# v of the experts gathered as four slots of 32 tokens, eight turns behind u

## The diff under test

The lag of v becomes 8 turns for every tile. A gather of v now takes four slots (one per group of 32 partitions) of one group of 32 tokens, so its indices are those of u regrouped by 32x32 block copies instead of a transpose on PE. Gelu, the coefficients and Z are made for each chunk of 8 turns. Z is a product of the regrouped coefficients with four stacked 32x32 identities (`fold`); the matmul with it adds the four slots of each token. Two Z buffers alternate. v has a ring of two sets throughout. For the sample tokens the four 32-row parts of the sum are added by one more matmul with `fold` at the end. Nothing is changed in the other streams.

The diff, cut to its core:

```diff
-    RING_U, RING_V = 2, 2
+    RING_U, RING_V, CHUNK = 2, 2, 8
+    LAG, CHUNKS = CHUNK, SPAN // CHUNK
...
-    U_TURNS = lambda t: SPAN if t < LAST else NS // G
-    V_TURNS = lambda t: SPAN if t < LAST else NS // G
+    TURNS = lambda t: SPAN if t < LAST else NS // G
...
-        eid_s = sb("eid_s", [P, NS], U32)
-        eidT = [sb(f"eidT{u}", [P, P], U32) for u in range(2)]
+        eid_s, gate_s, fold = sb("eid_s", [P, NS], U32), sb("gate_s", [P, NS]), sb("fold", [P, NS])
...
-        gl_s = sb("gl_s", [NS, SLOTS])
-        Z = sb("Z", [P, 4, NS, NS])
+        eid_v, coef_v = [sb(f"eid_v{u}", [P, G, SPAN], U32) for u in range(2)], sb("coef_v", [P, G, CHUNK])
+        Z = [sb(f"Z{u}", [P, G, CHUNK, NS]) for u in range(2)]
...
-        v_late = sems("v_late0 v_late1", 0)
-
-
-        LATE = (LAST - 1) * SPAN + 12
-        v_places = [(vb[u], v_loaded[u]) for u in range(RING_V)] + [(ub[u], v_late[u]) for u in range(RING_U)]
-        v_place = lambda n: n % RING_V if n < LATE else (n - LATE) % len(v_places)
-        v_uses = lambda n: sum(v_place(k) == v_place(n) for k in range(n + 1))
+        taken = lambda t, j: slice(j * G, j * G + G)
+        slots = lambda t, j, e: slice(j * G + e, j * G + e + 1)
+        chunk = lambda j: slice(j // CHUNK * CHUNK * G, (j // CHUNK + 1) * CHUNK * G)
         with nc.Block() as block:
...
                 def rows_of_v():
                     for t in range(LAST + 1):
-                        for j in range(V_TURNS(t)):
+                        for j in range(TURNS(t)):
                             n = t * SPAN + j
-                            yield n + SPAN - 2.5
-                            if j == 0:
-                                pool.wait_ge(own.eidT_ready, t + 1)
-                            if LATE + RING_V <= n < LATE + RING_V + RING_U:
-                                pool.wait_ge(own.dotted, LAST * SPAN + U_TURNS(LAST))
-                            elif n >= LATE + RING_V:
-                                pool.wait_ge(own.v_used, n - len(v_places) + 1)
-                            elif n >= RING_V:
+                            yield n + LAG - 2.5
+                            if j == 0 and t < LAST:
+                                pool.wait_ge(own.spread, G * G * (t + 1))
+                            if n >= RING_V:
                                 pool.wait_ge(own.v_used, n - RING_V + 1)
-                            rows, loaded = v_places[v_place(n)]
                             for e in range(G):
-                                token = e * NS + j if t < LAST else e * 8 + j
-                                pool.indirect_dma_start(rows[e][:, :], None, a.peer_v,
-                                                        bass.IndirectOffsetOnAxis(ap=eidT[t % 2][:, token:token + 1], axis=0)
-                                                        ).then_inc(loaded, 16)
-
-                pool.memset(Z[:, :, :, :], 0.0).then_inc(own.zeroed, 1)
+                                at = eid_s[:, slots(t, j, e)] if t == LAST else eid_v[t % 2][:, e, j:j + 1]
+                                pool.indirect_dma_start(vb[n % RING_V][e][:, :], None, a.peer_v,
+                                                        bass.IndirectOffsetOnAxis(ap=at, axis=0)
+                                                        ).then_inc(v_loaded[n % RING_V], 16)
+
                 in_time(rows_of_u(), rows_of_v())
             @block.vector
...
@@ -2789,54 +2772,80 @@
                 def choices():
                     yield -2 * SPAN
                     dve.wait_ge(s.constants_loaded, 32 + CREDIT)
+                    for q in range(QUARTERS):
+                        rows = slice(q * NS, (q + 1) * NS)
+                        dve.tensor_copy(fold[rows, :], r.ident[rows, rows])
                     for k in range(LAST + 1):
                         yield from choose(k)
-                        if k == LAST:
-                            dve.wait_ge(s.chosen, LAST + 1 + CREDIT)
+                        dve.wait_ge(s.chosen, k + 1 + CREDIT)
+                        if k < LAST:
+                            if k > 1:
+                                dve.wait_ge(own.v_used, (k - 1) * SPAN)
+                            by_turn = eid[k % 2].rearrange("p (j s) -> p s j", s=G)
                             for q in range(QUARTERS):
-                                dve.tensor_copy(eid_s[q * NS:(q + 1) * NS, :], eid[k % 2][0:NS, q * NS:(q + 1) * NS]).then_inc(own.eid_s_ready, 1)
-                        yield k * SPAN + 0.14
-                        dve.wait_ge(own.eid_turned, k + 1)
-                        if k > 1:
-                            dve.wait_ge(own.v_used, (k - 1) * SPAN)
-                        dve.tensor_copy(eidT[k % 2][:, :], pe_t).then_inc(own.eidT_ready, 1)
+                                for e in range(QUARTERS):
+                                    dve.tensor_copy(eid_v[k % 2][q * NS:(q + 1) * NS, e, :], by_turn[e * NS:(e + 1) * NS, q, :]).then_inc(own.spread, 1)
+                        else:
+                            for q in range(QUARTERS):
+                                rows, cols = slice(q * NS, (q + 1) * NS), slice(q * NS, (q + 1) * NS)
+                                dve.tensor_copy(eid_s[rows, :], eid[k % 2][0:NS, cols]).then_inc(own.sample_spread, 1)
+                                dve.tensor_copy(gate_s[rows, :], gate[k % 2].rearrange("p h k -> p (h k)")[0:NS, cols]).then_inc(own.sample_spread, 1)
                 def dots():
                     for t in range(LAST + 1):
-                        for j in range(U_TURNS(t)):
+                        for j in range(TURNS(t)):
                             n = t * SPAN + j
                             yield n + 0.2
                             if j == 0:
                                 dve.wait_ge(own.x_copied, t + 1)
-                                if t:
-                                    dve.wait_ge(own.gelu_ready, t)
...
+                                                               accum_out=act_in[:, slots(t, j, e)])
                             ins.then_inc(own.dotted, 1)
-                        yield n + 0.32
-                        dve.wait_ge(own.gelu_ready, t + 1)
-                        if t:
-                            dve.wait_ge(own.coef_turned, t)
-                        gates = gate[t % 2][:, :, :].rearrange("p h k -> p (h k)")
-                        if t < LAST:
-                            dve.tensor_tensor(coef[:, :], gl[:, :], gates, ALU.mult).then_inc(own.coef_ready, 1)
-                        else:
-                            for q in range(QUARTERS):
-                                dve.tensor_copy(gl_s[:, q * NS:(q + 1) * NS], gl[q * NS:(q + 1) * NS, 0:NS]).then_inc(own.gl_s_ready, 1)
-                            dve.wait_ge(own.gl_s_ready, QUARTERS)
-                            dve.tensor_tensor(coef[0:NS, :], gl_s[:, :], gates[0:NS, :], ALU.mult).then_inc(own.coef_ready, 1)
+
+                def coefficients():
+                    for t in range(LAST + 1):
+                        gates = gate_s if t == LAST else gate[t % 2].rearrange("p h k -> p (h k)")
+                        for j in range(0, TURNS(t), CHUNK):
+                            m_, cols = (t * SPAN + j) // CHUNK, chunk(j)
+                            yield t * SPAN + j + CHUNK - 0.15
+                            if j == 0:
+                                dve.wait_ge(s.chosen, t + 1 + CREDIT)
+                                if t == LAST:
+                                    dve.wait_ge(own.sample_spread, 2 * QUARTERS)
+                            dve.wait_ge(own.gelu_ready, m_ + 1)
+                            dve.tensor_tensor(coef[:, cols], gl[:, cols], gates[:, cols], ALU.mult).then_inc(own.coef_ready, 1)
+                            dve.wait_ge(own.coef_ready, m_ + 1)
+                            by_turn = coef[:, cols].rearrange("p (j s) -> p s j", s=G)
+                            if t < LAST:
+                                for q in range(QUARTERS):
+                                    for e in range(QUARTERS):
+                                        dve.tensor_copy(coef_v[q * NS:(q + 1) * NS, e, :], by_turn[e * NS:(e + 1) * NS, q, :]).then_inc(own.coef_spread, 1)
+                                dve.wait_ge(own.coef_spread, G * G * (m_ + 1))
+                                by_turn = coef_v[:, :, :]
+                            if m_ > 1:
+                                dve.wait_ge(own.v_used, (m_ - 1) * CHUNK)
+                            shape = [P, G, CHUNK, NS]
+                            dve.tensor_tensor(Z[m_ % 2][:, :, :, :], by_turn.unsqueeze(3).broadcast_to(shape),
+                                              fold[:, :].unsqueeze(1).unsqueeze(1).broadcast_to(shape), ALU.mult).then_inc(own.Z_ready, 1)
                 def results():
                     for t in range(LAST + 1):
-                        at = t * SPAN + SPAN + V_TURNS(t) - 0.1
```

(124 more changed lines are left out.)

2 lines of the change are left out of this document (removed).

## What the kernel has to compute

```python
def block(xb):                                    # 128 tokens
    ...
    best, j = lax.top_k(cand, PEER_TOPK)
    eidx = jnp.take_along_axis(cidx, j, axis=-1).reshape(PEER_BLOCK, PEER_HEADS * PEER_TOPK)
    gate = jax.nn.softmax(best, axis=-1).reshape(PEER_BLOCK, PEER_HEADS * PEER_TOPK)
    u = u_tab[eidx]
    a = jax.nn.gelu(jnp.einsum('td,tkd->tk', xb, u).astype(jnp.float32), approximate=False) * gate
    return jnp.einsum('tk,tkd->td', a.astype(xb.dtype), v_tab[eidx])
```

## Where the time went without the edit

| | us |
|---|---|
| median of three runs | 5256.21 |
| the profiled execution, its own time | 5245.83 |
| its span in the trace | 5243.9 |
| PE busy | 3384.1 (65%) |
| VectorE (DVE) busy | 2504.0 (48%) |
| GpSimd (POOL) busy, nearly all of it issuing gathers | 2108.8 (40%) |
| ScalarE (ACT) busy | 599.2 (11%) |
| bytes moved, mean rate | 1571.39 MB, 300 GB/s |
| mean granted TensorE clock | 0.786 |

### Profiler output for the unedited kernel

How to read it: one execution, slowest core, us unless ns; L and a number is a source line. 1 busy time by engine, 2 the same in 40 slices (tenths; PEclk the granted TensorE clock), 3 DMA queues, 4 the chain that set the end, 5 groups by cost and what they waited for, 6 DMA issues and landing times.

```text
span 5243.9 us, 53261 instructions
## 1 busy us (share of the span) xinstructions
PE 3384.1 (65%) x17078; PEld 1761.2 (34%) x17078; DVE 2504.0 (48%) x6034; ACT 599.2 (11%) x1583; POOL 2108.8 (40%) x2221
## 2 busy tenths in 40 slices
PE   6699656769786678489768566667673327343334
PEld 3355335548574454123223222222231104110000
DVE  2011334641156755655564466566567655436620
ACT  1000122310000111001000022222220000000000
POOL 0000100100003323665566555455456656557766
PEclk8899877979898767689889678788886655665667
DMA  5912533224557756999999999999999999999999
GB/s 194 319 58 73 189 122 110 80 63 155 175 179 283 256 180 225 374 412 402 391 384 413 382 368 354 377 393 376 360 384 382 409 385 409 416 407 409 399 375 364
DMA packets 584155, 1571.39 MB, mean 300 GB/s; under 512 B 73049, under 2 KB 244409, under 8 KB 581898
## 3 DMA queue, kind: packets, MB, share of 16 engines
q0 software_dynamic: 305664, 1110.68, 54.4%
q1 hardware_dynamic: 223290, 355.49, 19.4%
q10 hardware_dynamic: 54960, 102.27, 5.8%
HBM read 1498.02 MB, written 118.85 MB: 308 GB/s over the span
## 4 chain that ended last, share of the span: by engine, by line
PE 24%; DMA 17%; DVE 15%; POOL 12%; issue 8%; SPq 1%; ACT 1%; ACTq 0%; DVEq 0%; POOLq 0%
DVE peer_ub L2817 9%; DMA peer_ub<-in_peer_u,peer_eid 7%; DMA peer_vb<-in_peer_v,peer_eidT 6%; POOL peer_ub L2697 6%; POOL peer_vb L2716 5%; PE peer_acc L2942 5%; PE peer_bank L2383 5%; PE peer_wide L2386 2%; PE peer_bank L1517 2%; PE peer_bank L2435 2%; PE peer_bank L2411 1%; PE peer_wide L1532 1%; DMA peer_arena<-in_w_out 1%; PE peer_bank L1221 1%; PE peer_wide L1550 1%
## 5 line engine op out<-in xcount | busy, mean ns | idle before, releaser
L2697 POOL DMA_INDIRECT peer_ub<-in_peer_u,peer_eid x1024 | 996.9, 974 | 1380.5 <-DVE peer_act_in L2817 738.6
L2817 DVE CUSTOM_DVE_ANT_0 peer_ub<-peer_ub,peer_xp 128x1024 f32<-128x1024 f32 x1056 | 1229.1, 1216 | 583.9 <-DMA peer_ub<-in_peer_u,peer_eid 539.8
L2942 PE MATMUL peer_acc<-peer_vb,peer_Z 128*32 128x512 f32 x4000 | 735.0, 847 | 818.5 <-DMA peer_vb<-in_peer_v,peer_eidT 818.1
L2716 POOL DMA_INDIRECT peer_vb<-in_peer_v,peer_eidT x1000 | 967.7, 968 | 586.5 <-PE peer_acc L2942 313.6
L2942 PEld LDWEIGHTS peer_acc<-peer_vb,peer_Z 128*32 128x32 f32 x4000 | 120.6, 135 | 1191.4 <-DMA peer_vb<-in_peer_v,peer_eidT 941.1
L269 PE MATMUL proj_acc<-w_in,xT 128*128 128x436 f32 x1152 | 426.8, 534 | 44.0 <-DMA w_in<-in_w_in 40.7
L2383 PE MATMUL peer_bank<-peer_arena 128*128 128x256 f32 (+1 forms) x1152 | 357.4, 463 | 33.3 <-DMA peer_arena<-in_o_mla_blocks 18.7
L1517 PE MATMUL peer_bank<-ident,peer_arena 128*128 128x128 f32 x1024 | 218.0, 319 | 134.7 <-DVE peer_arena L1702 104.2
L269 PEld LDWEIGHTS proj_acc<-w_in,xT 128*128 128x128 f32 x1152 | 220.8, 192 | 249.7 <-issue 244.6
L489 POOL TENSOR_TENSOR lat_ytmp<-lat_y,lat_ytab 128x192 f32<-128x192 f32 x36 | 21.2, 588 | 641.4 <-DMA lat_ytab<-in_rope_dil 639.3
L2383 PEld LDWEIGHTS peer_bank<-peer_arena 128*128 128x128 f32 x1152 | 222.0, 195 | 161.4 <-issue 140.7
(11 more groups left out here) (440 smaller groups left out, 4098.3 us busy)
## 6 DMA issues: line engine op xcount, KB each, us to landing
peer_arena<-in_gate_blocks SPq DMA_DIRECT2D x72, 512.0 KB, 3.6
peer_arena<-in_cache_mla ACTq DMA_DIRECT2D x256, 144.0 KB
peer_arena<-in_cache_mla SPq DMA_DIRECT2D x256, 144.0 KB
out<-in_cache_dil ACTq DMA_DIRECT2D x8, 4088.0 KB, 85.6
peer_arena<-in_query_blocks SPq DMA_DIRECT2D x48, 512.0 KB, 6.6
peer_arena<-in_cache_dil SPq DMA_DIRECT2D x144, 128.0 KB, 15.2
peer_ub<-in_peer_u,peer_eid POOLq DMA_INDIRECT x1024
peer_vb<-in_peer_v,peer_eidT POOLq DMA_INDIRECT x1000
```

The costliest lines, as they stand in the source:

```text
L2697: pool.indirect_dma_start(ub[n % RING_U][e][:, :], None, a.peer_u, bass.IndirectOffsetOnAxis(ap=at, axis=0)).then_inc(u_loaded[n % RING_U] ...
L2716: pool.indirect_dma_start(rows[e][:, :], None, a.peer_v, bass.IndirectOffsetOnAxis(ap=eidT[t % 2][:, token:token + 1], axis=0)).then_inc(l ...
L2817: ins = dve.tensor_tensor_reduce(out=ub[n % RING_U][e][:, :], in0=ub[n % RING_U][e][:, :], in1=xp[:, :], scale=1.0, scalar=0.0, op0=ALU.mu ...
L2942: mm = pe.matmul(acc[c][e * NS:(e + 1) * NS, :], Z[:, e, j, :], rows[e][:, c * 512:(c + 1) * 512], start=(j == 0), stop=(j == V_TURNS(t) - 1))
```

## Measured

New time over old: 1.0033, so close to no change.

The changed kernel takes 5264.72 us (median of 18 runs, 5245.28 to 5278.59) against 5243.81 us for the kernel before (18 runs in all, the three of the table above among them): a ratio of 1.0033, 95% interval 1.0019 to 1.0047. The profiled execution took 5251.5 us, 13 us under its median, so the two traces differ by 6 us (spans 5243.9 and 5249.9) where the medians differ by 21. The change is 0.33% slower where 0.8% faster was forecast.

A forecast was written before the change was run, and what follows sets the result against it. The prediction took the transfer engines to bound most of the stretch from about 1552 us to the end. It summed 5256 - 148 + 45 + 40 + 20 = 5213 us and predicted 5215 us, range 5130 to 5300 us.

The forecast's parts named there:

- the room in the early stretch: From 1660 to 1968 us, u gathered alone at a transfer share of 0.66, leaving 0.34 x 308 = 105 us free.
- the share of VectorE's new work that would show: Over 33 chunks, a third of VectorE's 130 us of new work exposed, as VectorE is about half busy.
- -148 + 20: At the end: 24 v turns leave, 24 x 6.2 = 148 us less; two lost u buffers give back 20 us.
- +45: Early stretch from about turn 8: 24 moved v turns crowd PE and the transfers, giving back 45 us.
- +40: Chunk work on VectorE, about 4 us in each of 33 chunks, plus ScalarE table reloads: 40 us exposed.
- PE as a limit there: Early stretch: matmuls of 24 v turns add 70 us to PE's 220.7 of 308 us, 94% busy.
- ScalarE's table reloads: At the chunks: more reloads of ScalarE's tables, counted with VectorE's 130 us, with no size of their own.
- The way to end slower that I named: VectorE's blocks between dots run transfers dry: all 130 us exposed with reloads, early stretch gives back 70, ending near 5330 us.

## Review

### Why the prediction was wrong

The forecast was 5215 us; the change measured 0.33% slower (ratio 1.0033, 1.0019 to 1.0047; medians 5264.72 and 5243.81 us). The main cause: the shorter lag takes 121 us off the end, and slightly more is lost ahead of it. Turns 0 to 64 of the 264 turns of u lose 77 us, mostly because the v gathers that moved there met transfer engines that were already nearly full: without the gathers of 22 early v turns 45 us of that came back. Turns 104 to 184 lose 51 us, where 4.7 us of new work on VectorE at the end of each chunk of 8 turns delays a chain of PE and VectorE: with the sixteen small copies of a chunk made one, 26 us of that came back.

Two steps failed: the room in the early stretch, taken from one average, and the share of VectorE's new work that would show, taken as a third everywhere. In the two traces the forecast terms -148 + 20, +45 and +40 came out as -121, +77 and +56 (51 in turns 104 to 184, 7 behind them, 2 less in turns 64 to 104), and turn 0 came 6 us earlier: 6 us slower in sum, where 43 us less was forecast.

- **The end, forecast at 148 us less and 20 us back for the lost buffers: right in sum.** From the last u turn to the end the kernel took 195.3 us before and 74.2 us after, 121 us less against 128. No run measured the two terms apart.
- **The early stretch, forecast at +45 us: right in kind, too small, and priced with the wrong share.** Turns 0 to 64 took 77 us more; 64 us of that went when the lag was put back to 32 turns. I divided free transfer time evenly over 1660 to 1968 us by one average share of 0.66. In turns 8 to 16 the share was 0.93, in turns 16 to 24 0.68 and in turns 24 to 32 0.50, while the moved work came evenly from turn 8 on. Without the gathers of 22 early v turns, their matmuls kept, turns 8 to 24 fell from 215.8 to 170.8 us and the kernel took 5213.88 us. What was read as u alone was so only to 1934 us, where v's first gathers were issued.
- **PE as a limit there (forecast 94% busy): wrong.** In turns 8 to 24 it was busy 145 of 216 us. With seven of eight matmuls of 22 v turns left out and all gathers kept, turns 8 to 24 took 215.2 us, the same.
- **VectorE's blocks, forecast at a third of 130 us: right in work, wrong in exposure.** The work was 4.7 us a chunk, close to the 4 I gave it, but it was not exposed evenly. In turns 64 to 104 VectorE had been waiting for u's rows to land; the blocks went into those waits and the stretch took 505.0 us against 506.7. In turns 104 to 184, where PE and VectorE hand small tiles back and forth for the sample tokens' attention, VectorE had been waiting mostly for PE; its busy time and the stretch both grew by 50 us. Ten chunk ends cost 4.4 us each there, nearly all of the block. With one copy for sixteen that fell to 1.5 us each and the kernel took 5225.39 us, 0.9951 of before.
- **ScalarE's table reloads, named with them: no cost that the time shows.** With a square for gelu, 47 of 84 loads gone, the kernel took 5268.74 us (ratio 1.0051), no less than with gelu.
- **The way to end slower that I named, all 130 us of VectorE's work and 70 us of the early stretch, had the right parts but gave them 200 us.** All that was lost between turn 0 and the last u turn came to 133 us.

The change splits in two. Chunks, copies and the ring of two with the old lag of 32 turns made the kernel 5367.33 us, 116 us over the 5251.45 us of before beside it (ratio 1.0234); against that, the lag of 8 turns takes about 102 us off (5264.72 us). With one copy for sixteen, which leaves the coefficients not regrouped, the short lag was worth 0.5%; whether a correct regrouping can be had at that price was not tried.

What stays open: about 25 us between turns 104 and 184 that remain with one copy for sixteen (1164.6 us against 1139.6) and also with the product for Z cut to an eighth (1164.0 us), where VectorE is busy only 14 us longer than before. The index copies of two tiles in that stretch are 6.9 us of VectorE; whether they are part of it was not tried. The traces also account for only 6 of the 21 us between the medians. Of the 18 runs of the changed kernel the six below 5260 us had a mean granted clock of 0.777 to 0.781 and the other twelve of 0.772 to 0.777; whether the clock is the cause of that or follows from it, no run shows.

### What to carry to other kernels

Work moved in time to where an engine is free on average must be laid over that engine's share in slices no longer than the work itself: 0.66 was 0.93, then 0.68, then 0.50. New work on an engine cost nothing where that engine had been waiting for transfers, and nearly its full length where a chain of small steps passed through it, though the transfer engines showed a share of 1.00 in both places. So price it by stretch, by what the engine waits for there, not by one fraction for the run. Sixteen copies of 32x8 floats cost 2.9 us where one of 128x32 cost 0.2 us: count the instructions, not the floats.

### What the runs showed of the hardware

A copy of 32x8 floats on VectorE took 164 ns in the median (158 to 420) and 182 ns on average, and one of 128x32 floats 190 ns in the median and 207 ns on average: sixteen times the instructions for the same floats took 93.2 us instead of 6.6 us over the run. The Trainium skill, page "VectorE: DVE Perf Modes", section on the TRN2 errata, says that each instruction pays a fixed latency and gives (N+151)/0.96 ns for an fp32 add of two tensors of N elements a partition. Taken for the product for Z as well (N = 1024), that gives an estimate of 1224 ns, and the trace has 1226.

The transfer engines moved 412 GB/s at a share of 1.03 (turns 8 to 16 of the changed kernel); the 67 gathers issued in that window are 35 of its 42 MB, in rows of 4 KB.

Two buffer sets did not keep the transfer engines as full as four did when v ran nearly alone: 244 us at a share of 0.80 with two sets, 195 us at 0.92 with four, for as many v turns. With two sets GpSimd waited 67.9 us for PE to free one, with four 16.2 us. The two kernels also differ in the chunk work and in the order of the gathered rows, so the number of sets was not changed alone.
